# Delta-rule output with tokens on partitions: row-sum norm and a turn in the next chunk

## What was changed

The operands of the output's two products change places, so that the output has tokens on partitions. ScalarE squares it one head at a time with a sum along each row, and takes a root of 128x4. In the next chunk VectorE inverts these four columns and scales the output from bank 2 into SBUF; TensorE turns it into bank 3 in level 2 of the inversion, and VectorE multiplies by norm weight and gate at once. The turns of V into bank 2 move behind those of k and q, and VectorE's scaling of V behind slot 1.

```diff
@@ GpSimd
-            def finish(c):
-                pool.wait_ge(o1_done, c + 1)
-                pool.wait_ge(z_loaded, c * 16 + 16)
-                pool.tensor_tensor(o[:, :], o[:, :], zg[:, :], ALU.mult).then_inc(out_done, 1)
...
-                if not first:
-                    finish(c - 1)
@@ ScalarE
+            def output_roots(c):
+                act.wait_ge(o_squared, c + 1)
+                act.activation(rr[:, 8:12], oss[:, :], ACT.Sqrt, bias=eps[:, 0:1], scale=1.0 / DK).then_inc(oroots_done, 1)
...
                 act.wait_ge(o_done, c + 1)
-                act.activation(osq[:, :], bank(2), ACT.Square).then_inc(osq_done, 1)
-                if not first:
-                    act.wait_ge(o1_done, c)
-                act.activation(o_raw[:, :], bank(2), ACT.Copy).then_inc(o_kept, 1)
+                for h in range(HEADS):
+                    m = act.activation(col(osq[:, :], h), col(bank(2), h), ACT.Square, accum_out=oss[:, h:h + 1])
+                m.then_inc(o_squared, 1)
                 slot(c, par, 12)
                 if more:
                     roots(c + 1)
-                act.wait_ge(msq_done, c + 1)
-                act.activation(orr[:, :], bank(3), ACT.Sqrt, bias=eps[:, 0:1]).then_inc(oroot_done, 1)
+                output_roots(c)
                 slot(c, par, 13)
@@ TensorE
+            def turn_output(c):
+                pe.wait_ge(o_kept, c + 1)
+                for h in range(HEADS):
+                    m = pe.transpose(col(bank(3), h), col(o_rows[:, :], h), ident)
+                m.then_inc(o_turned, 1)
...
-                pe.wait_ge(oroot_done, c + 1)
+                pe.wait_ge(s_upd, c + 1)
                 pe.wait_ge(gbc_done, c + 1)
...
-                pe.wait_ge(o_kept, c + 1)
-                for h in range(HEADS):
-                    m = pe.transpose(col(bank(2), h), raw[:, 8 + h, :], ident)
-                m.then_inc(raw_turned, 1)
                 slot(c, par, 1)
...
                 m.then_inc(kq_turned, 1)
+                wait_at_least(pe, o_kept, c)
+                for h in range(HEADS):
+                    m = pe.transpose(col(bank(2), h), raw[:, 8 + h, :], ident)
+                m.then_inc(raw_turned, 1)
                 slot(c, par, 2)
...
                     slot(c, par, level + 3)
+                    if level == 2 and not begun:
+                        pe.wait_ge(m_done, c + 1)
+                        turn_output(c - 1)
...
                 for h in range(HEADS):
-                    pe.matmul(col(bank(2), h), col(S_[:, :], h), col(qdec[:, :], h), start=True, stop=False)
-                    m = pe.matmul(col(bank(2), h), col(vnew[:, :], h), col(intra[:, :], h), start=False, stop=True)
+                    pe.matmul(col(bank(2), h), col(qdec[:, :], h), col(S_[:, :], h), start=True, stop=False)
+                    m = pe.matmul(col(bank(2), h), col(intra[:, :], h), col(vnew[:, :], h), start=False, stop=True)
...
                 slot(c, par, 12)
-                pe.wait_ge(osq_done, c + 1)
-                pe.wait_ge(s_upd, c + 2)
-                pe.matmul(bank(3), ones_mean[:, :], osq[:, :], start=True, stop=True).then_inc(msq_done, 1)
                 slot(c, par, 13)
@@ VectorE
-            def invert(c, h):
-                dve.wait_ge(oroot_done, c + 2)
-                dve.reciprocal(col(orr[:, :], h), col(orr[:, :], h)).then_inc(orr_done, 1)
+            def normalise(c):
+                dve.wait_ge(orecips_done, c + 1)
+                wait_at_least(dve, o_turned, c)
+                dve.tensor_tensor(heads(o_rows[:, :]), heads(bank(2)), per_head(rr[:, 8:12]), ALU.mult).then_inc(o_kept, 1)
+
+            def invert_output(c):
+                dve.wait_ge(oroots_done, c + 1)
+                dve.reciprocal(rr[:, 8:12], rr[:, 8:12]).then_inc(orecips_done, 1)
 
             def finish(c):
-                dve.wait_ge(orr_done, c * HEADS + HEADS)
-                dve.wait_ge(o_kept, c + 2)
+                dve.wait_ge(o_turned, c + 1)
+                dve.wait_ge(z_loaded, c * 16 + 16)
                 dve.wait_ge(o_free, c + 1)
-                dve.scalar_tensor_tensor(o[:, :], o_raw[:, :], gain[:, 0:1], orr[:, :], ALU.mult, ALU.mult).then_inc(o1_done, 1)
+                dve.scalar_tensor_tensor(o[:, :], bank(3), gain[:, 0:1], zg[:, :], ALU.mult, ALU.mult).then_inc(out_done, 1)
...
+                if not first:
+                    invert_output(c - 1)
                 slot(c, par, jj, 0)
+                if not first:
+                    normalise(c - 1)
                 dve.wait_ge(rows_done, c + 1)
                 dve.tensor_tensor(heads(gd[:, :]), heads(bank(3)), per_head(cc(gc)), ALU.subtract).then_inc(g_diff_done, 1)
+                slot(c, par, jj, 1)
                 dve.wait_ge(raw_turned, c + 1)
                 dve.tensor_tensor(heads(vb[:, :]), heads(bank(2)), per_head(cc(beta)), ALU.mult).then_inc(v_scaled, 1)
-                slot(c, par, jj, 1)
...
-                    if level <= HEADS and not first:
-                        invert(c - 1, level - 1)
-                    if level == HEADS + 1 and not first:
-                        finish(c - 1)
                     if level < IN_HALF:
                         dve.wait_ge(x_done, c * (LEVELS - 2) + level)
                         dve.tensor_tensor(X[:, :], X[:, :], half_bank(2), ALU.subtract).then_inc(x_sub, 1)
+                    if level == 2 and not first:
+                        finish(c - 1)
```

More of the change, by code:

```diff
@@ L587, in delta_and_attention @@
         ss = sbuf("pb_ss", [P, 8], F32)
-        rr = sbuf("pb_rr", [P, 8], F32)
+        rr = sbuf("pb_rr", [P, 12], F32)
+        oss = sbuf("pb_oss", [P, HEADS], F32)
         coef = sbuf("pb_coef", [P, HEADS], F32)
         betag = sbuf("pb_betag", [P, NC, HEADS], F32)
-        kn, kbg, kdec, qn, vb, knT, qnT, gbc, gd, E, egr, XT, U, WT, vnew, S_, intra, qdec, osq, orr, o, o_raw = (
+        kn, kbg, kdec, qn, vb, knT, qnT, gbc, gd, E, egr, XT, U, WT, vnew, S_, intra, qdec, osq, o, o_rows = (
             sbuf("pb_" + n, [P, C4], F32) for n in
-            "kn kbg kdec qn vb knT qnT gbc gd E egr XT U WT vnew S intra qdec osq orr o o_raw".split())
+            "kn kbg kdec qn vb knT qnT gbc gd E egr XT U WT vnew S intra qdec osq o o_rows".split())
         L, L21, M, X, XTh_, Y, Z = (sbuf("pb_" + n, [P, H4], F32) for n in "L L21 M X XTh Y Z".split())
@@ L597, in delta_and_attention @@
         eps = sbuf("pb_eps", [P, 1], F32)
-        ones_mean = sbuf("pb_ones", [P, P], F32)
         qkv = [sbuf(f"pb_qkv{v}", [P, 2, 12 * P], F32) for v in range(len(DILS))]
@@ L615, in delta_and_attention @@
          raw_loaded, z_loaded, stored, raw_turned, gbc_done, rows_done, kq_turned, grams_done, scores_done,
-         b0_turned, z_done, xt_done, x_done, u_done, w_done, p1_done, o_done, s_done, msq_done,
+         b0_turned, z_done, xt_done, x_done, u_done, w_done, p1_done, o_done, s_done,
          squared, roots_done, knT_copied, qnT_copied, abs_done, e_done, egr_done, z_copied, u_copied, w_copied,
-         osq_done, o_kept, kq_raw_turned, betag_done, k_side_done, oroot_done, coef_steps, k_scaled, q_scaled, v_scaled, g_diff_done, m_done, l_done, mask_done,
-         xt_sub, x_sub, i1_done, intra_done, qdec_done, vnew_done, s1_done, s_upd, orr_done, o1_done, out_done) = (
+         o_kept, o_turned, kq_raw_turned, betag_done, k_side_done, coef_steps, k_scaled, q_scaled, v_scaled, g_diff_done, m_done, l_done, mask_done,
+         xt_sub, x_sub, i1_done, intra_done, qdec_done, vnew_done, s1_done, s_upd, out_done, o_squared, oroots_done, orecips_done) = (
             sem("pb_" + n) for n in
@@ L622, in delta_and_attention @@
             raw_loaded z_loaded stored raw_turned gbc_done rows_done kq_turned grams_done scores_done
-            b0_turned z_done xt_done x_done u_done w_done p1_done o_done s_done msq_done
+            b0_turned z_done xt_done x_done u_done w_done p1_done o_done s_done
             squared roots_done knT_copied qnT_copied abs_done e_done egr_done z_copied u_copied w_copied
-            osq_done o_kept kq_raw_turned betag_done k_side_done oroot_done coef_steps k_scaled q_scaled v_scaled g_diff_done m_done l_done mask_done
-            xt_sub x_sub i1_done intra_done qdec_done vnew_done s1_done s_upd orr_done o1_done out_done""".split())
+            o_kept o_turned kq_raw_turned betag_done k_side_done coef_steps k_scaled q_scaled v_scaled g_diff_done m_done l_done mask_done
+            xt_sub x_sub i1_done intra_done qdec_done vnew_done s1_done s_upd out_done o_squared oroots_done orecips_done""".split())
         rate_loaded = sem("pb_rate_loaded")
@@ L746, in _ @@
         def _(pool):
-            pool.memset(ones_mean[:, :], 1.0 / DK).then_inc(consts_set, 1)
             pool.memset(eps[:, :], EPS).then_inc(consts_set, 1)
@@ L755, in _ @@
                 pool.memset(bias[v][:, 0, :].rearrange("p (h k) -> p h k", h=AH)[:, :, 0:P], -BIG).then_inc(consts_set, 1)
-            pool.wait_ge(consts_set, 11)
```

(32 more changed lines are left out.)

## What the kernel has to compute

```python
def step(state, xs):
    u_i, w_i, q_i, k_i, a_i, gl_i = xs
    v_new = u_i - jnp.einsum('bhcd,bhde->bhce', w_i, state)
    o_i = jnp.einsum('bhcd,bhde->bhce', q_i, state) + jnp.einsum('bhij,bhje->bhie', a_i, v_new)
    state = state * gl_i[..., None, None] + jnp.einsum('bhcd,bhce->bhde', k_i, v_new)
    return state, o_i
...
def rmsnorm(x, g):
    xf = x.astype(jnp.float32)
    y = xf * lax.rsqrt(jnp.mean(xf * xf, axis=-1, keepdims=True) + RMS_EPS)
    return (y * g.astype(jnp.float32)).astype(x.dtype)
...
o_dn = rmsnorm(o_dn.astype(x.dtype), g_dn_out) * jax.nn.silu(z_dn.reshape(B, S, DN_HEADS, DN_DV))
```

## Where the time went without the edit

| | |
|---|---|
| time, median of 3 runs | 3568.34 us (3562.52 to 3568.68) |
| the profiled execution's span | 3561.9 us |
| PE (TensorE) busy in the span | 3279.8 us, 92% |
| DVE (VectorE) busy | 2230.9 us, 63% |
| ACT (ScalarE) busy | 1474.5 us, 41% |
| POOL (GpSimd) busy | 1460.7 us, 41% |

### Profiler output for the unedited kernel

One profiled execution on the slowest core, in us unless ns is written; L12 is line 12 of the kernel. 1 busy time (PEld: TensorE's weight loads), 2 busy tenths in 40 slices (PEclk: granted clock), 3 DMA queues, 4 the chain that ended last, 5 costly groups with the idle time before them and its releaser, 6 DMA issues. The chain is left out here.

```text
span 3561.9 us, 64454 instructions
## 1 busy us (share of the span) xinstructions
PE 3279.8 (92%) x25026; PEld 3103.3 (87%) x25026; DVE 2230.9 (63%) x2828; ACT 1474.5 (41%) x3046; POOL 1460.7 (41%) x903
## 2 busy tenths in 40 slices
PE   8999999878888888886978999999999899999997
PEld 7999999837777777766968999999999899999997
DVE  6554122265666666667849999999988344334665
ACT  5111122136666666653324444454444344433332
POOL 3111111002222222222306988988887345555232
PEclk9999999968999999998988999999999999999998
DMA  3224244375333333316453563654433455465221
GB/s 120 73 78 78 94 165 165 129 225 151 91 100 86 90 99 91 102 50 199 132 160 127 173 204 112 198 187 138 159 113 99 164 172 191 158 216 182 93 84 68
DMA packets 304821, 473.49 MB, mean 133 GB/s; under 512 B 62830, under 2 KB 250414, under 8 KB 287232
## 3 DMA queue, kind: packets, MB, share of 16 engines
q1 hardware_dynamic: 304584, 470.21, 41.8%
HBM read 342.08 MB, written 161.50 MB: 141 GB/s over the span
## 5 line engine op out<-in xcount | busy, mean ns | idle before, releaser
L78 PE MATMUL gu_ps<-gu_xhi,gu_whi 128*128 128x344 f32 x1848 | 598.3, 324 | 18.4 <-DVE gu_xlo L2566 13.6
L80 PE MATMUL gu_ps<-gu_xlo,gu_whi 128*128 128x344 f32 x1848 | 594.1, 321 | 0.0
L79 PE MATMUL gu_ps<-gu_xhi,gu_wlo 128*128 128x344 f32 x1848 | 590.6, 320 | 0.0
L2407 POOL TENSOR_TENSOR gu_wlo<-gu_wsum,gu_whi 128x512 fp32r<-128x512 f32 x264 | 418.9, 1599 | 95.2 <-ACT gu_whi L2433 95.1
L78 PE MATMUL pa_proj<-pa_h_hi,pa_whi 128*128 128x412 f32 x1160 | 407.6, 351 | 24.3 <-DVE pa_h_lo L409 16.6
L79 PE MATMUL pa_proj<-pa_h_hi,pa_wlo 128*128 128x412 f32 x1160 | 407.4, 351 | 0.0
L80 PE MATMUL pa_proj<-pa_h_lo,pa_whi 128*128 128x412 f32 x1160 | 406.1, 350 | 0.0
L78 PEld LDWEIGHTS gu_ps<-gu_xhi,gu_whi 128*128 128x128 f32 x1848 | 349.3, 189 | 22.9 <-DVE gu_xlo L2566 12.5
L2910 POOL TENSOR_TENSOR pe_wlo<-down_w,pe_whi 128x1408 fp32r<-128x1408 f32 x76 | 256.1, 3379 | 253.9 <-ACT pe_whi L2945 253.8
L79 PEld LDWEIGHTS gu_ps<-gu_xhi,gu_wlo 128*128 128x128 f32 x1848 | 349.9, 189 | 0.4
L80 PEld LDWEIGHTS gu_ps<-gu_xlo,gu_whi 128*128 128x128 f32 x1848 | 349.2, 189 | 0.0
(11 more groups left out here) (397 smaller groups left out, 7578.7 us busy)
## 6 DMA issues: line engine op xcount, KB each, us to landing
gu_w<-in_w_gate_up SPq DMA_DIRECT2D x66, 1024.0 KB, 5.6
down_w<-in_w_down SPq DMA_DIRECT2D x78, 704.0 KB, 4.1
scratch_at<-pa_work SPq DMA_DIRECT2D x24, 1024.0 KB, 5.6
pb_qkv<-scratch_at SPq DMA_DIRECT2D x32, 768.0 KB, 6.6
scratch_a<-gu_row SPq DMA_DIRECT2D x110, 172.0 KB, 5.7
out_new_cache_k<-in_cache_k SPq DMA_DIRECT2D x8, 2046.0 KB, 11.3
out_new_cache_v<-in_cache_v SPq DMA_DIRECT2D x8, 2046.0 KB, 11.5
pa_w<-in_w_in SPq DMA_DIRECT2D x29, 512.0 KB, 5.7
```

What stands on the lines that cost most here:

```text
L78: pe.matmul(out, w_hi, a_hi, start=first, stop=False)
L79: pe.matmul(out, w_lo, a_hi, start=False, stop=False)
L80: return pe.matmul(out, w_hi, a_lo, start=False, stop=last)
L2407: pool.tensor_tensor(w_lo[:, i, :], w_piece(W_PIECES[i], par), w_hi[:, i, :].bitcast(F32), ALU.subtract).then_inc(w_lo_done, 1)
```

## Timing with the edit

Slower: a run takes 0.55% more time than it did.

The kernel after takes 3585.53 us (median of four runs, 3576.74 to 3592.12), the kernel before 3567.14 us beside it: a ratio of 1.0055, 95% interval 1.0042 to 1.0068. The change costs about 20 us where a gain of 14 us was forecast.

The account below looks back on a forecast made before the run. TensorE was taken to bound the chunk stage; 0.2 to 0.4 us plus 0.7 less 0.3 made some 0.7 us a chunk, 11 us, plus about 3 at the end: 3553 us, 8 in 10 between 3536 and 3566.

Parts of the forecast that it names:

- TensorE's own work counts, so the product with the ones is worth 1.1 us less the turns: End of each chunk: about 0.8 us of TensorE's saving comes free, output turns cost 0.6; net 0.2 to 0.4 us.
- The turns of V leave the wait they filled, 0.3 us: Start of each chunk: turns of V no longer fill TensorE's wait for the exponentials, a loss of 0.3 us a chunk.
- Four reciprocals fewer on VectorE give 0.7 us a chunk: Inversion levels: VectorE loses 3.8 us a chunk; of TensorE's 1.2 us waits tied to it, 0.7 us counted as recovered.
- The end of the stage shrinks by 3 us: End of the last chunk: the serial reciprocals and the gating on GpSimd shrink by about 3 us.
- The way to the other side that the prediction named: Before bank 2 frees for V: root, reciprocal, scaling make TensorE wait 1.5 us; net loss 0.8, 3581 us; slower 0.08.

## Looking back

### Why the prediction was wrong

The main cause of the loss is TensorE's clock. It stands at 2.4 or at 1.2 GHz; a fall is a stay at 1.2 GHz, and a stay two or three times as long as the shortest counts as two or three. Over 740 us of the chunk stage the granted clock went from 0.99 to 0.94, with 28 falls in place of 5. Nine of them lie at starts of chunks, where the change leaves TensorE with a longer wait; nine lie at W and U, the two products behind the inversion, where its waits are as before; ten lie where the loop turns back, in place of five. A fall at W and U or behind the first exponentials costs about 1.6 us, and such falls make some 28 of the 32.8 us by which 15 chunks of the profiled run got longer.

That the falls are the cause is shown by a kernel that only adds: with useless products put into three of TensorE's waits, and nothing moved, the changed kernel took 3570.07 us in place of 3585.53, with a clock of 0.98 and falls at loop edges only. That is 1.0017 of the kernel before (1.0008 to 1.0026), where the changed kernel stood at 1.0055. The filler lengthens a chunk that no fall disturbs from 48.0 to 48.4 us, 6 us over 16 chunks, which is the size of that rest. So without the added falls the change would cost next to nothing, and it would win next to nothing either. The four timed runs of the changed kernel point the same way: 3592.12 and 3585.86 us with a mean clock of 0.956, 3585.20 with 0.959, 3576.74 with 0.962.

The prediction had no term for the clock; all its sums were at the clock of before, and it gave no reason for that. Turns of k that took 0.60 us in the kernel before took 1.06 us in the changed kernel, behind a wait of 2.64 us. The Trainium skill, "TensorE: Matmul & The Clock Gate", section "What's actually happening", says of this gate that "the default state is throttled, and activity releases the throttle." The trace agrees, as far as that pair of rows goes.

Point by point:

- *TensorE's own work counts, so the product with the ones is worth 1.1 us less the turns.* This is the step that failed first. From the product with kdec, which updates the state, to the next chunk's gate product 0.9 us a chunk was won, where 0.8 us was forecast. But then TensorE waits for the first exponentials of the attention, and these come when VectorE has scaled k and q, added the bias and taken the maximum. Of the saved time 0.6 us came back as waiting: from the gate product to the exponentials 3.8 us in place of 3.2. Two runs show it. With that product alone taken out of the kernel before, that wait grew from 1.64 to 1.97 us; an undisturbed chunk was still 0.4 us shorter, but 12 falls in place of 5 used that up, and the time was 3567.53 us, ratio 1.0006. With VectorE's first attention step put ahead of the scaling in the kernel after, the wait shrank from 2.64 to 1.61 us.
- *The turns of V leave the wait they filled, 0.3 us.* The mechanism was right and the size nearly: 0.4 us a chunk came back when they alone were put ahead of the wait again. What was not seen is that behind the longer wait they leave (2.64 us in place of 1.64) the clock goes down: with useless products in that wait alone, or with the turns of k and q moved into it, no fall at a chunk start was left.
- *Four reciprocals fewer on VectorE give 0.7 us a chunk.* Too much: without them alone the kernel before took 3562.16 us, ratio 0.9990, and the inversion was 0.3 us shorter a chunk. The prediction counted 1.2 us of TensorE's waits a chunk as hanging on VectorE there. Only the one of 0.42 us at level 3 of the inversion hung on the reciprocals; the larger part, the waits for exponentials, lies at the start of the chunk, where none of the four ran.
- *The end of the stage shrinks by 3 us.* Right: from the last update of the state to the first product of the next stage 26.2 us before (1593.3 to 1619.5), 23.6 us after (1627.4 to 1651.0).

Together, at full clock, a chunk takes 48.0 us in place of 47.8: minus 0.9 at the end, plus 0.6 of wait, plus 0.4 for V, and 0.4 for the turn of the output against 0.3 of relief. The forecast was a gain of 0.7 us a chunk. So the sum was already wrong by 0.9 us a chunk, some 14 us, without the clock, and the falls turned no gain into the loss.

The way to the other side that the prediction named gave 3581 us, near what was measured, but by another mechanism: the turns of V waiting 1.5 us for root, reciprocal and scaling of the output. That its time came close is luck. In the chunk looked at, VectorE had scaled the output by 1179.02, ahead of TensorE's first turn of exponentials (1179.68) and of the turns of V (1182.29, without a wait). Only when V was turned ahead of the exponentials did TensorE wait for the scaled output, 2.04 us, and that kernel took 3565.31 us.

What stays open is why W and U fall to 1.2 GHz in 9 of the 16 chunks. The work of TensorE ahead of them and its two waits are the same in both kernels. The timeline before:

```profile
1142.43 0.65 PE L1047 MATMUL pb_ps<-pb_XT,pb_L 64*64 64x64 f32 x8 [0.53 <-issue]
...
1143.99 0.68 PE L1058 MATMUL pb_ps<-pb_Y,pb_X 64*64 64x64 f32 x8
1145.17 1.16 PE L1069 MATMUL pb_ps<-pb_XT,pb_kbg 128*128 128x128 f32 x8 [0.51 <-DVE pb_XT L1226]
1146.16 1.06 PE L1072 MATMUL pb_ps<-pb_vb,pb_XT 128*128 128x128 f32 x8
```

and after:

```profile
1107.76 0.65 PE L1045 MATMUL pb_ps<-pb_XT,pb_L 64*64 64x64 f32 x8 [0.53 <-issue]
...
1109.32 0.68 PE L1059 MATMUL pb_ps<-pb_Y,pb_X 64*64 64x64 f32 x8
1110.50 1.95 PE L1070 MATMUL pb_ps<-pb_XT,pb_kbg 128*128 128x128 f32 x8 [0.51 <-DVE pb_XT L1236]
1112.25 1.91 PE L1073 MATMUL pb_ps<-pb_vb,pb_XT 128*128 128x128 f32 x8
```

The same products take 1.16 and 1.06 us, or 1.95 and 1.91 us. Filling the wait of 0.51 us with turns that had to be done anyway removed all of these falls in the stretch (3567.65 us). But so did moving the turns of k and q at the start of the chunk, which leaves the waits ahead of W untouched (3561.64 us). The length of the chunk alone does not decide it: the kernel before, lengthened to 48.2 us by useless work, had three of these falls, and so had it at 47.5 us, without the reciprocals. That the moment at which the waits come decides it fits all of this, but was argued, not shown.

### What to carry to other kernels

Before counting saved work on the bounding engine as saved time, look at its next wait: if that wait ends by another engine's chain, the saving becomes idle time there, and on TensorE a longer idle stretch can cost the clock as well. When a change moves work, put independent work that must be done anyway into the waits it leaves: moving turns into three waits, with no work added or removed, took this kernel from 3585.53 to 3551.00 us, 0.9952 of the kernel before (0.9939 to 0.9965).

### What the runs showed of the hardware

- Useless work on TensorE made this kernel faster: 3585.53 to 3570.07 us (1.0055 to 1.0017 of the kernel before) with ten small products a chunk.
- Falls to 1.2 GHz at the starts of chunks that follow without a loop edge came in the five kernels where TensorE waits there for 1.97, 2.04, 2.14 or 2.64 us (3 to 9 falls each), though not behind every such wait; in the nine kernels with waits of 0.85 to 1.77 us, before among them, there was none.
- The same products behind the same two waits of 0.53 and 0.51 us ran at 2.4 GHz in all 16 chunks of one kernel and at 1.2 GHz in 9 of 16 of another.
